# A decoder block on 8 cores: the conditioning vector's modulation matrix held with an output feature per partition

**Profiler page.** How to read it: one execution, slowest core, us unless ns; L and a number is a source line. 1 busy time by engine, 2 the same in 40 slices (tenths; PEclk the granted TensorE clock), 3 DMA queues, 4 the chain that set the end, 5 groups by cost and what they waited for, 6 DMA issues and landing times.

```text
span 454.2 us, 5503 instructions; the slowest of 8 cores (439.0 to 454.2 us)
## 1 busy us (share of the span) xinstructions
PE 387.4 (85%) x1938; PEld 326.2 (72%) x1938; DVE 324.4 (71%) x470; ACT 270.5 (60%) x423; POOL 102.9 (23%) x102
## 2 busy tenths in 40 slices
PE   0696699999999989588596898698896899999993
PEld 0595588889999989355575687576584688887782
DVE  0574968364699898686355667756858999998984
ACT  3546555675666754656947851325544888887871
POOL 0262630411252416591002385000000000000000
PEclk9999799999999988799977999989989999999998
DMA  7955625671447857787704032397998799999951
GB/s 189 340 200 206 220 100 210 238 245 66 159 139 242 302 165 238 290 253 265 222 0 188 0 104 58 134 367 228 330 331 353 219 304 351 346 323 314 352 203 46
DMA packets 25229, 100.37 MB, mean 221 GB/s; under 512 B 3057, under 2 KB 4337, under 8 KB 21874
## 3 DMA queue, kind: packets, MB, share of 16 engines
q1 hardware_dynamic: 24050, 92.94, 61.0%
q0 software_dynamic: 1152, 7.08, 4.5%
HBM read 97.39 MB, written 2.62 MB: 220 GB/s over the span
## 4 chain that ended last, share of the span: by engine, by line
issue 24%; PE 10%; DMA 8%; DVE 6%; ACT 3%; SPq 0%; DVEq 0%; POOLq 0%; POOL 0%; ACTq 0%
DVE rows L1075 4%; DMA arena<-ada_sums 3%; DMA raw<-in_w_ada 2%; PE ps L196 1%; DMA ada_sums<-rows 1%; PE ps L197 1%; PE ps L198 1%; DMA prob<-in_kmask 1%; PE ps L1209 1%; PE ps L1273 1%; DVE mx L1129 1%; ACT whi L174 1%; PE ps L1565 1%; PE ps L1199 1%; PE ps L1261 1%
## 5 line engine op out<-in xcount | busy, mean ns | idle before, releaser
L181 DVE TENSOR_TENSOR wlo<-raw,whi 128x1024 fp32r<-128x1024 f32 (+2 forms) x65 | 81.6, 1275 | 22.3 <-ACT whi L174 21.9
L174 ACT ACTIVATE whi<-raw 128x1024 fp32r<-128x1024 f32 (+2 forms) x65 | 66.8, 1039 | 39.1 <-DMA raw<-in_panels 22.5
L181 DVE TENSOR_TENSOR wlo<-xraw,whi 128x1024 fp32r<-128x1024 f32 x54 | 65.1, 1221 | 8.1 <-ACT whi L174 7.3
L174 ACT ACTIVATE whi<-xraw 128x1024 fp32r<-128x1024 f32 x54 | 56.6, 1060 | 20.6 <-PE ps L198 20.5
L196 PE MATMUL ps<-whi,uhi 128*128 128x296 f32 (+3 forms) x176 | 61.4, 349 | 8.6 <-DVE wlo L181 8.2
L197 PE MATMUL ps<-wlo,uhi 128*128 128x296 f32 (+3 forms) x176 | 60.1, 342 | 0.0
L198 PE MATMUL ps<-whi,ulo 128*128 128x296 f32 (+3 forms) x176 | 59.9, 341 | 0.0
L196 PE MATMUL ps<-uhi,whi 128*128 128x512 f32 (+1 forms) x96 | 37.7, 393 | 9.3 <-DVE ulo L613 7.8
L196 PEld LDWEIGHTS ps<-whi,uhi 128*128 128x128 f32 x176 | 34.2, 194 | 14.9 <-DVE wlo L181 10.8
L196 PE MATMUL ps<-whi,u2hi 128*128 128x512 f32 x88 | 35.9, 408 | 2.5 <-DVE u2lo L1476 1.6
L336 POOL TENSOR_TENSOR ada_raw<-ada_raw 128x1024 f32<-128x1024 f32 (+1 forms) x12 | 26.2, 2182 | 46.4 <-ACT ada_raw L321 45.9
(11 more groups left out here) (278 smaller groups left out, 823.7 us busy)
## 6 DMA issues: line engine op xcount, KB each, us to landing
raw<-in_panels SPq DMA_DIRECT2D x58, 512.0 KB, 8.2
xraw<-in_panels SPq DMA_DIRECT2D x54, 512.0 KB, 10.7
ada_raw<-in_w_ada SPq DMA_DIRECT2D x9, 1024.0 KB, 7.4
ada_raw<-in_w_ada POOLq DMA_DIRECT2D x6, 1024.0 KB, 6.7
raw<-in_w_ada SPq DMA_DIRECT2D x5, 1024.0 KB, 5.4
arena<-in_x SPq DMA_DIRECT2D x4, 1024.0 KB, 12.6
gsig<-in_w_ada SPq DMA_DIRECT2D x4, 1024.0 KB, 10.5
arena<-ada_sums SPq DMA_DIRECT2D x1, 2048.0 KB, 12.2
```

What stands on the lines that cost most here:

```text
L174: act.activation(m.whi[:, n % SLOTS, 0:width(n)], raw(m, n), ACT.Copy).then_inc(m.w_hi, 1)
L181: dve.tensor_tensor(m.wlo[:, n % SLOTS, 0:width(n)], raw(m, n), m.whi[:, n % SLOTS, 0:width(n)], ALU.subtract).then_inc(m.w_lo, 1)
```

**Old kernel.**

- median of 3 runs: 455.59 us (454.0 to 463.38)
- profiled execution, slowest core: 454.2 us
- profiled execution, all cores: 439.0 to 454.2 us
- TensorE busy: 387.4 us (85%)
- VectorE busy: 324.4 us (71%)
- ScalarE busy: 270.5 us (60%)
- GpSimd busy: 102.9 us (23%)
- moved by DMA: 100.37 MB, mean 221 GB/s

**Task.**

```python
def reference(x, c, positions, w_ada, b_ada, ...):
    ada = jax.nn.silu(c) @ w_ada + b_ada                      # 1024 -> 6 x 1024
    sh1, sc1, gt1, sh2, sc2, gt2 = split(ada, 6)
    u = rmsnorm(x, g_mix) * (1.0 + sc1) + sh1
    z = u @ w_in                                              # 1024 -> 4520 columns
    qm, km, vm, om, ipre, fpre, q_lat, kv_lat, kr_raw, gate_m, gate_a = split(z)
    hm = mlstm(silu(conv(qm, km)), vm, ipre, fpre)            # 4 heads of 128
    y_m = (sigmoid(om) * rmsnorm_per_head(hm)) @ w_branch_m
    y_a = mla_attention(q_lat, kv_lat, kr_raw) @ w_branch_a   # 8 heads
    y = sigmoid(gate_m) * y_m + sigmoid(gate_a) * y_a
    h = x + gt1 * (y @ w_out)
    u2 = rmsnorm(h, g_ffn) * (1.0 + sc2) + sh2
    g_, up = split(u2 @ w_ffn_in)                             # 2 x 2816 columns
    h = h + gt2 * ((silu(g_) * up) @ w_ffn_out)
    return rmsnorm(h, g_final)
```

**Patch.** The matrix is laid out by the host with an output feature per partition and its 1,024 weights along the free dimension: 48 blocks of 128 x 1024, two to a load of 1 MB, so 24 loads as before. silu(c) is broadcast to all partitions and held as 128 x 1024. One VectorE instruction multiplies a block by it and accumulates along the row into one column of a 128 x 48 tile. All 24 pairs are in the project stage, 8 of them ahead of the steps of the first product and 16 behind it. ScalarE and GpSimd have no part in the sums any more, and nothing of them goes through memory. Shift and scale are read from the tile as columns; the two gates, which are needed as rows, are spread by TensorE (8 products of a broadcast column with the identity) and copied by ScalarE. Key columns of the first product are all taken in order of k, and the three panels P_LV are split ahead of the key convolutions.

```diff
-        def ada_piece(dve, own, n, first=0, last=KT):
-
-            acc = ada_acc[:, acc_slot(n), :]
-            if first == 0:
-                ada_here(dve, n)
-                acc_free(dve, n)
-                own.then(dve.tensor_scalar(acc, ada_slot(n)[:, 0, :], csil[:, 0:1], None, ALU.mult))
-            for k in range(max(first, 1), last):
-                own.wait()
-                ins = dve.scalar_tensor_tensor(out=acc, in0=ada_slot(n)[:, k, :], scalar=csil[:, k:k + 1], in1=acc, op0=ALU.mult, op1=ALU.add)
-                if k < KT - 1:
-                    own.then(ins)
-            if last == KT:
-                ins.then_inc(ada_dve, 1)
-
-        def ada_products(act, n):
-
-            ada_here(act, n)
-            for k in range(KT):
-                ins = act.activation(ada_slot(n)[:, k, :], ada_slot(n)[:, k, :], ACT.Copy, scale=csil[:, k:k + 1])
-            ins.then_inc(ada_prod, 1)
-
-        def ada_sums(pool, own, n):
-
-            r = ada_slot(n)
-            if n < ADA_ACT[-1]:
-                pool.wait_ge(ada_prod, ADA_ACT.index(n) + 1)
-            else:
-                ada_here(pool, n)
-                for k in range(KT):
-                    own.then(pool.tensor_scalar(r[:, k, :], r[:, k, :], csil[:, k:k + 1], None, ALU.mult))
-                own.wait()
-            acc_free(pool, n)
-            for half in (4, 2):
-                own.then(pool.tensor_tensor(r[:, 0:half, :], r[:, 0:half, :], r[:, half:2 * half, :], ALU.add))
-                own.wait()
-            pool.tensor_tensor(ada_acc[:, acc_slot(n), :], r[:, 0, :], r[:, 1, :], ALU.add).then_inc(ada_pool, 1)
+            if n >= ADA_SLOTS:
+                eng.wait_ge(ada_done, n - ADA_SLOTS + 1)
+            eng.dma_start(ada_slot(n), io.w_ada[2 * n:2 * n + 2].rearrange("s p k -> p s k")).then_inc(ada_landed[n % ADA_SLOTS], 16)
...
+        def ada_pair(dve, n):
+
+            dve.wait_ge(ada_landed[n % ADA_SLOTS], 16 * (n // ADA_SLOTS + 1))
+            for i in range(2):
+                w = ada_slot(n)[:, i, :]
+                ins = dve.scalar_tensor_tensor(out=w, in0=w, scalar=1.0, in1=csil[:, :], op0=ALU.mult, op1=ALU.mult,
+                                               accum_out=m.ada[:, 2 * n + i:2 * n + i + 1])
+            ins.then_inc(ada_done, 1)
 
...
-            def ada(n):
-                if n >= 3:
-                    ada_wait(sp, n - 3)
-                sp.dma_start(ada_slot(n), kn(io.w_ada[n], KT)).then_inc(ada_landed[n % 3], 16)
-
...
-            for n in ADA_ACT[2:]:
-                if n == NFIRST + 4:
-                    latent_scale()
-                if n == ADA_ACT[-1]:
-                    query_scale()
-                ada_sums(pool, own, n)
-                ada_store(pool, n)
-                for nxt in ADA_ACT[ADA_ACT.index(n) + 1:][:1]:
-                    ada_load(pool, nxt)
-            for n in ADA_ACT[-2:]:
-                pool.wait_ge(ada_stored[acc_slot(n)], 16 * (later(n) // 2 + 1))
+            latent_scale()
+            query_scale()
             m.pool_steps = own.n
...
-                dve.wait_ge(aff_done, k + 1)
-                sums = banks(m, 7)
-                own.then(dve.tensor_tensor(aff[:, KT + k:KT + k + 1], sums[:, 0:1], col(m, "b_sh1", k), ALU.add))
-                step(dve.tensor_tensor(aff[:, k:k + 1], sums[:, 2:3], col(m, "b_sc1", k), ALU.add))
-                dve.scalar_tensor_tensor(out=aff[:, k:k + 1], in0=aff[:, k:k + 1], scalar=1.0, in1=col(m, "g_mix", k),
+                ada_pair(dve, k)
+                dve.wait_ge(ada_done, k + 1)
+                dve.tensor_tensor(aff[:, KT + k:KT + k + 1], m.ada[:, 2 * k:2 * k + 1], col(m, "b_sh1", k), ALU.add).then_inc(aff_ready, 1)
+                dve.scalar_tensor_tensor(out=aff[:, k:k + 1], in0=m.ada[:, 2 * k + 1:2 * k + 2], scalar=col(m, "b_sc1", k), in1=col(m, "g_mix", k),
...
-            ada_piece(dve, own, 1)
             affine(0)
             low(P_KM, 1)
-
-            PIECES = {0: ((3, 1),), 1: ((4, 0),), 2: ((4, 1),), 3: ((6, 0),), 4: ((6, 1), (7, 0)), 5: ((7, 1),)}
+            affine(1)
             for k in range(KT):
                 u_low(k)
-                if k == 0:
-                    ada_piece(dve, own, 3, 0, KT // 2)
-                if k + 1 < KT:
-                    affine(k + 1)
+                if k + 2 < KT:
+                    affine(k + 2)
                 if k in (1, 3, 5):
                     low(P_KM + (k + 1) // 2, 1)
-                for n, half in PIECES.get(k, ()):
-                    ada_piece(dve, own, n, half * KT // 2, (half + 1) * KT // 2)
-            own.wait()
...
-            dve.wait_ge(ready, 5)
+            dve.wait_ge(ready, 4)
             dve.wait_ge(u_ready, KT)
             dve.wait_ge(ulo_ready, KT)
+            ada_pair(dve, 8)
+            low(P_LV, 2)
+            ada_pair(dve, 9)
+            low(P_LV + 2, 1)
             keys_in(0)
             keys_in(1)
-            low(P_LV, 1)
             keys_conv(0)
-            low(P_LV + 1, 1)
             keys_conv(1)
-            low(P_LV + 2, 1)
+            ada_pair(dve, 10)
             keys_in(2)
             keys_in(3)
             low(P_V, 1)
             keys_conv(2)
+            ada_pair(dve, 11)
             low(P_V + 1, 1)
             keys_conv(3)
-            ada_piece(dve, own, NFIRST + 1)
+            ada_pair(dve, 12)
+            ada_pair(dve, 13)
             low(P_V + 2, 1)
-            ada_piece(dve, own, NFIRST + 3)
+            ada_pair(dve, 14)
             low(P_V + 3, 1)
+            ada_pair(dve, 15)
 
...
-            ada_piece(dve, own, NFIRST + 7)
+            ada_pair(dve, 17)
+            ada_pair(dve, 18)
             low(P_QM + 2, 1)
...
-            ada_piece(dve, own, NFIRST + 9)
+            ada_pair(dve, 19)
+            ada_pair(dve, 20)
             low(P_QM + 3, 1)
+            ada_pair(dve, 21)
             low(P_QL, 2)
-            low(P_OM, 4)
+            ada_pair(dve, 22)
+            low(P_OM, 1)
+            ada_pair(dve, 23)
+            low(P_OM + 1, 3)
 
...
+            dve.wait_ge(ada_done, NADA)
+            shift, scale = (m.ada[:, 2 * KT:4 * KT].rearrange("p (k s) -> p s k", s=2)[:, n, :] for n in range(2))
+            b_sh2, b_sc2, g_ffn = (m.cols[:, COLS[n][0]:COLS[n][0] + KT] for n in ("b_sh2", "b_sc2", "g_ffn"))
+            own.then(dve.tensor_tensor(m.aff2[:, KT:2 * KT], shift, b_sh2, ALU.add))
+            step(dve.tensor_tensor(m.aff2[:, 0:KT], scale, b_sc2, ALU.add))
+            dve.tensor_tensor(m.aff2[:, 0:KT], m.aff2[:, 0:KT], g_ffn, ALU.mult)
+            c = COLS["b_gt1"][0]
+            dve.tensor_tensor(m.gcol[:, :], m.ada[:, 4 * KT:6 * KT], m.cols[:, c:c + 2 * KT], ALU.add)
             m.dve_steps = own.n
...
-            def first_sums(n):
-
-                ada_here(pe, 0)
-                pe.wait_ge(c_sil, 1)
-                for k in range(KT):
-                    mm = pe.matmul(banks(m, 7)[:, 2 * n:2 * n + 2], ada_slot(0)[:, k, n * P:(n + 1) * P], csil[:, k:k + 2], start=k == 0, stop=k == KT - 1)
-                if n:
-                    mm.then_inc(aff_done, 1)
-
-            def sums(k):
-                ada_wait(pe, k)
-                pe.wait_ge(aff_ready, k)
-                for n in range(2):
-                    mm = pe.matmul(banks(m, 7)[:, 2 * n:2 * n + 2], ada_acc[:, acc_slot(k), n * P:(n + 1) * P], m.ones[:, 0:2], start=True, stop=True)
-                mm.then_inc(aff_done, 1)
-
...
-            def late_piece(i, half):
-
-                acc = late_acc[:, 0, :]
-                if half == 0:
-                    dve.wait_ge(late_landed[0], 16 * (i + 1))
-                    if i:
-                        dve.wait_ge(late_stored[0], 16 * i)
-                    own.then(dve.tensor_scalar(acc, late_slot(0)[:, 0, :], m.csil[:, 0:1], None, ALU.mult))
-                for k in range(1, KT // 2) if half == 0 else range(KT // 2, KT):
-                    own.wait()
-                    ins = dve.scalar_tensor_tensor(out=acc, in0=late_slot(0)[:, k, :], scalar=m.csil[:, k:k + 1], in1=acc, op0=ALU.mult, op1=ALU.add)
-                    if k < KT - 1:
-                        own.then(ins)
-                if half:
-                    ins.then_inc(late_done[0], 1)
-
...
-                if h in (4, AH - 1):
-                    late_piece(3 if h > 4 else 2, 0)
                 turned(h)
-                if h in (4, AH - 1):
-                    late_piece(3 if h > 4 else 2, 1)
                 if h + 2 < AH:
                     maxima(h + 2)
-                if h < 4:
-                    late_piece(h // 2, h % 2)
...
-                sp.wait_ge(m.late_stored[e], 16 * len(LATE[e]))
-            sp.dma_start(acc, io.ada_sums).then_inc(m.acc_landed, 16)
             for n in range(P_BM + RAW + XRAW, NPANEL):
...
+            def gate(i, g):
+
+                act.wait_ge(gt_done, i + 1)
+                act.activation(g[:, :], banks(m, 6, D), ACT.Copy).then_inc(gt_ready, 1)
+
             for n in range(P_BM + SLOTS, P_OUT + 4):
```

(85 more changed lines are left out.)

165 lines of the change are left out of this document (40 added, 125 removed).

**Forecast.** TensorE was taken to bound the feed-forward and most of the project stage, but to wait for VectorE or a chain through it at the modulation work. 455.6 - 0 (project) - 15 (mix) - 4 (tail) = 437 us, between 426 and 447.

**After the run.** The kernel now needs 6.1% less time.

The changed kernel takes 426.53 us (424.49 to 426.97) against 455.26 us for the kernel before in the same runs: a ratio of 0.939 (95% interval 0.934 to 0.944), 28.7 us less. The profiled execution's slowest core had a span of 424.5 us.

A forecast was written before the change was run, and what follows sets the result against it.

The forecast's parts named there:

- The start: First product of the project stage: TensorE's waits around the first affine (5.19 us) and second step go; about 10 us sooner.
- The rest of the project stage: Later project stage: VectorE swaps five pieces (20 us) for sixteen pairs (about 40), giving back the 10 us; whole stage 0.
- VectorE as the limit there: Later project stage: VectorE, nearly full, sets when panels are ready, though ScalarE loses work; no separate size.
- The mix stage: Loop over heads: VectorE pieces (some 16 us) and load waits of 2.10 and 5.15 us; 15 of 25 us return.
- The tail: Tail: dropping the second scale's products saves a 3.38 us wait, the second gate's products are mostly hidden; 4 us in all.
- The way to end slower, a second pass for the accumulate: VectorE's 48 instructions: accumulating costs 1.2 us more each, starving TensorE; about 475 us, chance of slower 0.04.

**Why the prediction was right in its total and wrong in its parts.**

The prediction said 437 us, between 426 and 447; 426.5 was measured, at the very end of that range. The main cause of the 28.7 us is that the modulation sums no longer occupy the engines beside TensorE at the places where TensorE waits for them. Two parts of this were shown one by one in the kernel before. With ScalarE's and GpSimd's share left out of the project stage the time fell by 3.1%, 14 us; with the five pieces of the matrix (1 MB each) left out of the mix stage it fell by 2.0%, 9 us. With both of these and TensorE's sums out it was 428.7 us. In the project stage the larger part is GpSimd's: while it adds, VectorE's instructions stand still. The other way round, 24 additions put back on GpSimd beside the changed kernel's work cost 14.7 us in the profiled executions. The layout's part is that VectorE can take over everything: 24 pairs of 2 x 1.22 us are 59 us, where its 14 pieces, at 0.35 + 7 x 0.49 us, were 53 us and left ten pieces to others. The median core gained 25.6 us; the rest is that the slowest core lay nearer to it, which no run explains and the prediction did not have.

- **The start: 10 us sooner.** Nearly right in size: the first product went from 55.4 to 46.9 us, 8.5 us. The price of a VectorE instruction was right (1.22 us, and 0.08 us to read the accumulator). The reason was right for a small part only. The prediction blamed the first affine's wait of 5.19 us for TensorE's small products, and the chain through TensorE at the second step. The first wait went, but the product began no sooner (37.2 and 37.1 us), as the second pair took its place. With the small products left out alone in seven of eight steps the product was 2.2 us shorter and the kernel not faster (a ratio of 1.000, 0.993 to 1.006). Without ScalarE's and GpSimd's work it was 4.4 us shorter, and without both 7.2 us, so the parts nearly add. Most of the 4.8 us that TensorE lost ahead of the second step was GpSimd's doing: four VectorE instructions there took 5.05 us beside GpSimd's additions and 1.84 us without them. Moving half a piece behind the second affine did not help: that affine came 4 us sooner in the loop, the low part of u behind it came later, and the kernel was no faster.
- **The rest of the project stage: 0, the 10 us given back.** This is the step that failed. They were not given back, and the gate panels became 5.6 us shorter. The prediction called VectorE nearly full, added up its instructions (five pieces out, sixteen pairs in) and took the rest of its work as fixed. It was busy 58.4 of 73.6 us and 35.0 of 47.4 us in the two later stretches, and part of that was standing still: together it was busy 93.5 us before and 93.7 us after. Some of the pairs (two, 5 us) and two panels had moved into the first product's time. Most of the rest was time that VectorE had lost to GpSimd: eight instructions on the latents took 6.0 us and now take 2.2, the low parts of 32 panels 42.0 and now 37.6. The profile before had this in view, in instructions of 2.50, 1.43 and 0.89 us among others of 0.34 with the same shape. With GpSimd's later sums left out alone, those eight fell to 0.346 us each, VectorE was busy 12 us less, and the gate panels became 3.4 us shorter; with both helpers out, 6.3 us.
- **VectorE as the limit there.** Right, and closer than the result suggests: 19.5 us more on VectorE cost the changed kernel 13.7 us. Had GpSimd's work stayed beside it, about half of the gain would have been lost, by the 14.7 us above.
- **The mix stage: 15 us of the 25 found on VectorE.** Right in kind, too large: 8.4 us (87.3 to 78.9), and 8.6 us with the pieces alone left out. The prediction took 60% of VectorE's time between heads as on the path. The removed work was even more than it counted, 20.7 us in place of 16, again with instructions of up to 1.95 us among others of 0.49, and 9.1 us of waits for loads. Without it VectorE's waits for scores rose from 7.4 to 18.3 us: about two thirds of what was removed had stood beside TensorE's own work.
- **The tail: 4 us.** 2.2 us. The feed-forward kept its length, as it said (66.4 and 65.9 us for its first part).
- **The way to end slower, a second pass for the accumulate.** Not there: 1.22 us with accumulation, and 0.08 us for the read.

The errors on the project stage (15 us too little) and on the mix stage (7 us too much) partly cancelled. That the total fell inside the range is luck in that sense.

The Trainium skill, "SBUF — State Buffer", section "SBUF: two separate sides", says that a VectorE instruction with two SBUF inputs and a GpSimd instruction that reads SBUF take a shared pair of ports as an exclusive lock: the one that starts first has it for its whole length, and the other is blocked. The trace agrees: beside GpSimd's additions of 128x512 (1.28 us) VectorE's 1.22 us became 2.31, its 0.95 us 2.04, and its 0.18 us 1.25. A panel's low part, the latents and a pair each read two SBUF inputs, so by that page they are of the kind that is held up.

**What to carry to other kernels.**

Before adding up what an engine gets and gives, compare the shortest and the longest of each of its groups. Instructions of 2.50, 1.43 and 0.89 us among five of 0.34 are not its cost but a neighbour's, and that goes when the neighbour's work goes; work moved off GpSimd onto VectorE was almost free here for that reason. Busy time is not full use either: VectorE was called nearly full at 74 to 79% busy, with such standing still counted in. Where several parts are left out one by one, read them by stretches: in the total the single changes gave 0, 0, 2 and 3 us, hardly more than the noise, and the two helpers together 14, but that run also freed the first product, where 4.4 us of the 14 lay. And for work between the steps of a TensorE loop count only what exceeds TensorE's own time in each step, not a share of the whole; a wait there cost some 2.3 us beyond its own length, in products that came half as fast behind it.

**What the runs showed of the hardware.**

- A VectorE instruction of 128x1024 with two inputs in SBUF took 1.22 us alone and 2.31 us beside GpSimd additions of 128x512, whose own time rose from 1.28 us to a median of 2.04 us. One of 128x32 went from 0.18 to 1.25 us: the time added (1.07 to 1.09 us) did not depend on VectorE's own length.
- A multiply of two 128x1024 float32 tiles with accumulation along the row took 1.22 us, the same as a subtraction of that size, and 0.08 us to read the accumulator.
- Behind a gap of 4.82 us between two products TensorE's granted clock was 0.50 for 5 us, and products of 128x512 started 0.43 us apart instead of 0.23.
- Eight cores with one program began their first key product 7 us apart before and 1.7 us apart after. The slowest core therefore gained more than the median (29.7 and 25.6 us in the profiled executions). No run isolates the reason.
